# Hardware loops in place of unrolled ones over layers, tiles and expert groups

## The diff under test

On five engines the loop over layers becomes a loop of the engine's own sequencer (`Fori`): the body stands in the program once, the counter is a register, and a branch leads back. SyncE's loop over layers is one of them. The loops over the first three expert tiles (on POOL over all four) and over the groups of a tile become such loops too, nested in it. Wait values and slices that depend on a counter, such as `turn + 1` or `bass.ds(t * SLOTS + g * GRP + s_, 1)`, are then worked out from registers. The loops over the 8 slots, over a tile's two halves and over the steps of the mixer stay unrolled.

```diff
@@ sync @@
-            for l in range(0, depth):
+            with sp.Fori(0, depth) as l:
@@ tensor @@
-            for l in range(0, depth):
+            with pe.Fori(0, depth) as l:
...
-                        for g in range(g0, g1):
+                        with pe.Fori(g0, g1) as g:
...
-                for t in range(0, TT - 1):
+                with pe.Fori(0, TT - 1) as t:
@@ scalar @@
-            for l in range(0, depth):
+            with act.Fori(0, depth) as l:
...
-                        for g in range(g0, g1):
+                        with act.Fori(g0, g1) as g:
...
-                for t in range(0, TT - 1):
+                with act.Fori(0, TT - 1) as t:
@@ vector @@
-            for l in range(0, depth):
+            with dve.Fori(0, depth) as l:
...
-                        for g in range(g0, g1):
+                        with dve.Fori(g0, g1) as g:
...
-                for t in range(0, TT - 1):
+                with dve.Fori(0, TT - 1) as t:
@@ gpsimd @@
-            for l in range(0, depth):
+            with pool.Fori(0, depth) as l:
...
-                for t in range(0, TT):
+                with pool.Fori(0, TT) as t:
...
-                        for g in range(part * NGRP // 2, (part + 1) * NGRP // 2):
+                        with pool.Fori(part * NGRP // 2, (part + 1) * NGRP // 2) as g:
```

## The program it belongs to

```python
for l in range(DEPTH):                                  # DEPTH = 2
    ...
    y_a = _gla(...); y_b = _dsa(...); y_c = _rwkv7(...)
    merged = g_a * (y_a @ w_branch[l, 0]) + g_b * (y_b @ w_branch[l, 1]) + g_c * (y_c @ w_branch[l, 2])
    x = x + gt_m * (merged @ w_out[l])
    h2 = _rms(x, g_norm_ffn[l]) * (1.0 + sc_f) + sh_f
    x = x + gt_f * _peer(h2, peer_w_q[l], peer_keys[l], peer_u[l], peer_v[l])
return _rms(x, g_final)

def block(xb):                                          # _peer, for 128 tokens
    ...
    top_s, pos = lax.top_k(cand, PEER_TOPK)
    e_idx = jnp.take_along_axis(cand_idx, pos, axis=-1)
    gate = jax.nn.softmax(top_s, axis=-1)
    u_sel = u[e_idx]
    v_sel = v[e_idx]
    act = jax.nn.gelu(jnp.einsum('thkd,td->thk', u_sel, xb))
    return jnp.einsum('thk,thkd->td', gate * act, v_sel)
```

## The kernel as it stood

| | |
|---|---|
| median of 3 runs | 4995.67 us (4993.49 to 5002.27) |
| profiled execution, its own time | 5002.27 us |
| profiled execution, span | 5000.5 us |
| instructions in the span | 46222 |
| PE / DVE / POOL / ACT busy | 82% / 52% / 42% / 30% |
| granted TensorE clock, mean | 0.935 |
| instruction queues | 261 packets, 2.95 MB |
| chain that ended last | PE 25%, POOL 21%, issue 19%, DVE 13%, DMA 9% |

### Profiler output for the unedited kernel

How to read it: one execution, slowest core, us unless ns; L and a number is a source line. 1 busy time by engine, 2 the same in 40 slices (tenths; PEclk the granted TensorE clock), 3 DMA queues, 4 the chain that set the end, 5 groups by cost and what they waited for, 6 DMA issues and landing times.

```text
span 5000.5 us, 46222 instructions
## 1 busy us (share of the span) xinstructions
PE 4085.7 (82%) x12452; PEld 1976.0 (40%) x12452; DVE 2612.1 (52%) x5380; ACT 1478.2 (30%) x4170; POOL 2093.2 (42%) x2276
## 2 busy tenths in 40 slices
PE   5699999996777777787777999999877777877776
PEld 2387444553333233232234864454532332322222
DVE  6843235147656656654467422351566566566444
ACT  2121231213333333333312122221233333333333
POOL 4622000005666656666555210000066666666664
PEclk8899999998999899999978999999999989999999
DMA  6300111128999999999952001111299999999997
GB/s 225 109 1 1 43 63 64 59 74 345 404 386 393 388 391 392 392 402 415 385 198 76 1 1 56 56 59 59 101 372 404 381 397 383 397 401 387 403 409 316
DMA packets 223813, 1223.86 MB, mean 245 GB/s; under 512 B 18240, under 2 KB 59840, under 8 KB 89024
## 3 DMA queue, kind: packets, MB, share of 16 engines
q0 software_dynamic: 147456, 1073.81, 53.5%
q1 hardware_dynamic: 76096, 147.10, 8.4%
HBM read 1218.74 MB, written 2.10 MB: 244 GB/s over the span
## 4 chain that ended last, share of the span: by engine, by line
PE 25%; POOL 21%; issue 19%; DVE 13%; DMA 9%; PEld 5%; ACT 3%; DVEq 2%; PEldq 2%; POOLq 1%; ACTq 0%; SPq 0%
POOL reg L1777 14%; DMA reg<-uv,e_ic 7%; POOL e_ic L1774 7%; PE bank L888 4%; PE bank L567 3%; PE bank L456 3%; PEld bank L456 3%; PE bank L821 2%; PE bank L558 2%; DVE reg L1677 2%; DVE reg L1590 2%; DVE reg L1585 2%; PEld bank L749 1%; PE bank L649 1%; PE bank L630 1%
## 5 line engine op out<-in xcount | busy, mean ns | idle before, releaser
L888 PE MATMUL bank<-reg,hT 128*128 128x512 f32 x4096 | 2022.5, 637 | 616.7 <-ACT hT L1195 616.2
L1677 DVE CUSTOM_DVE_ANT_0 reg<-reg 128x1024 f32<-128x1024 f32 x1024 | 1256.4, 1227 | 1041.1 <-DMA reg<-uv,e_ic 963.7
L1777 POOL DMA_INDIRECT reg<-uv,e_ic x1024 | 1202.4, 1174 | 852.7 <-POOL e_ic L1774 757.8
L888 PEld LDWEIGHTS bank<-reg,hT 128*128 128x128 f32 x4096 | 773.0, 200 | 1863.6 <-ACT hT L1195 1103.8
L1774 POOL COPY e_ic<-e_idx 128x1 uint32<-128x1 uint32 x1024 | 496.3, 485 | 1462.6 <-DVEq L1655 1282.4
L1189 ACT ACTIVATE reg<-reg 128x1 f32<-128x1 f32 x1024 | 207.3, 202 | 1501.4 <-DVEq L1678 1501.4
L456 PE MATMUL bank<-hT,reg 128*128 128x512 f32 x1120 | 497.3, 598 | 8.2 <-issue 6.3
L1195 ACT ACTIVATE hT<-con,reg 128x128 f32<-128x128 f32 x1024 | 411.1, 401 | 72.3 <-issue 2.3
L456 PEld LDWEIGHTS bank<-hT,reg 128*128 128x128 f32 x1120 | 211.8, 191 | 283.6 <-issue 283.6
L1191 ACT ACTIVATE reg<-reg 128x1 f32<-128x1 f32 x1024 | 301.5, 294 | 71.7 <-issue 1.7
L1755 POOL TENSOR_TENSOR reg<-reg,con 128x512 f32<-128x512 f32 x112 | 140.8, 1270 | 392.7 <-ACTq L1014 223.1
(11 more groups left out here) (257 smaller groups left out, 3748.5 us busy)
## 6 DMA issues: line engine op xcount, KB each, us to landing
reg<-w_ada SPq DMA_DIRECT2D x36, 1024.0 KB, 5.2
reg<-w_mac SPq DMA_DIRECT2D x16, 1536.0 KB, 6.4
reg<-w_in SPq DMA_DIRECT2D x10, 2048.0 KB, 8.0
reg<-uv,e_ic POOLq DMA_INDIRECT x1024, 8.6
reg<-w_ada SPq DMA_DIRECT2D x6, 2048.0 KB, 12.1
reg<-w_mb SPq DMA_DIRECT2D x8, 1536.0 KB, 6.5
reg<-w_out SPq DMA_DIRECT2D x4, 2048.0 KB, 7.8
reg<-w_pq SPq DMA_DIRECT2D x4, 2048.0 KB, 7.8
```

Of the source, the lines that this page charges most:

```text
L888: last = mm(acc[j][:, :], e_diag[:, s_, :], e_row[s_][:, D + j * NB:D + (j + 1) * NB], start=False, stop=False)
L1677: V.tensor_tensor_reduce(e_row[s_][:, 0:D], e_row[s_][:, 0:D], e_hc, 1.0, 0.0, ALU.mult, ALU.add, e_dot[:, s_:s_ + 1])
L1777: pool.indirect_dma_start(e_row[s_], None, uv, bass.IndirectOffsetOnAxis(ap=e_ic[:, s_:s_ + 1], axis=0))\
```

## Expected

Expert stages were taken as bound by DMA engines at 0.97, with POOL pacing nearly as tightly; mixers by TensorE and chains between engines. Sum: 4996 + 40 + 10 - 20 = 5026 us, range 4945 to 5190.

## On the chip

Run time went up by 0.96%.

The changed kernel took 5040.49 us (median of 4 runs, 5031.98 to 5042.62) against 4994.58 us: it is slower by some 46 us. Three more runs took 5042.93 to 5050.72 us; over all seven the ratio is 1.0096 with a 95% interval of 1.0079 to 1.0113, which is 39 to 56 us. The profiled execution took 5041.36 us.

The account below looks back on a forecast made before the run.

Parts of the forecast that it names:

- register arithmetic ahead of waits in the mixer: Mixer waits after a drain expose their register steps: 500 exposed waits in the two layers at 0.08 us, +40 us.
- entering, leaving and restarting loops: In the looped engine programs, entering, leaving and restarting loops was estimated to add 10 us.
- a credit of 20 us for POOL's issue gaps: POOL's 36 unexplained issue gaps, 53.4 us, look like late code; a group body that stays loaded drops them, credited -20 us.
- The rival in which 53.4 us are gained: Register steps hidden everywhere and all POOL's gaps on the path: about 4945 us; chance of faster 0.24.
- The tail in which POOL's body is loaded anew at every group: Worse tail: POOL's loop body loaded anew at each of 128 group turns, 1.5 us each, +190 us; chance of slower 0.60.
- POOL's and VectorE's register steps hide within a group: Expert stages: POOL's steps run during a 1.45 us gather, VectorE's during its 963.7 us wait for rows; nothing counted for POOL.

## Review

### Why the time was near the prediction and most of its terms were not

The kernel became 46 us slower where 30 had been forecast (5040.49 against 5026 us). Direction and range held; the terms behind the sum mostly did not, and that the sum came near is in good part luck.

**The main cause.** At the end of an expert tile VectorE's loop over tiles branches back to a body of 601 instructions (846 run in one turn, less seven repeats of a group body of 35), and VectorE stands for 5.4 to 6.2 us, four times in the execution. Nobody covers it: TensorE, ScalarE and, through the row buffers, the gathers wait for the first dot product (POOL's waits for TensorE's release of a buffer rose from 160.9 to 210.9 us). With this one loop unrolled and all else as changed, the kernel took 5014.81 us, so 25.7 of the 46 us came back, and POOL's waits fell to 175.5 us. Branches to short bodies show nothing of the kind: ScalarE's tile body of 168 instructions restarts in 0.20 us, and POOL's tile body of 116 leaves its pace as it was, 2.48 us from copy to copy across the branch. When, on top of that unrolled loop, ScalarE's tile body was lengthened to 716 instructions by unrolling the groups inside it, its branch took 5.22 us in place of 0.20 and the time rose by 20.8 us.

That the engine is waiting for code is the reading that fits. In each of the eight long gaps (four on VectorE, and four on ScalarE with its long body) exactly one packet of 8 KB starts on an instruction queue, 1.6 to 2.0 us before the engine goes on; the trace does not say which engine the packet is for. The Trainium skill, "Runtime: NRT & Kernel Launch", section "Instruction fetch mechanics", says that the instruction memory of most engines is two blocks of 256 instructions, refilled in order, and that a taken branch to a place outside of them has to fetch it first. The traces agree: bodies of 116 and 168 instructions restart in about 0.2 us, bodies of 601 and 716 in 5.0 to 6.2 us; the limit itself was not bracketed more closely.

**Step: register arithmetic ahead of waits in the mixer, +40 us.** This failed. The copy of the first gather (L1774), which follows the mixer, started at 1112.79 us in place of 1108.74 in layer 1, 4.1 us late. In layer 2 it was 24.5 us late (3614.77 against 3590.32), where VectorE's last operation of layer 1 (L1704) had been 21.1 us late (2514.74 against 2493.63), so 3.3 us more. That is some 7 us, not 40, and it holds the branch between the layers too. In the profiled executions of all five kernels with looped mixers the same sum was 7 to 16 us, so chance is in it. Most steps must then run while an engine waits or while queued work executes. The price of 0.04 to 0.12 us came from gaps in a kernel that has no register steps; the steps themselves take 0.04 to 0.17 us on VectorE, so it was of the right size, and the 500 that were counted as exposed were too many.

**Step: entering, leaving and restarting loops, +10 us.** Right in kind, too small. It priced a restart without asking how long the body is. The four restarts of VectorE's tile loop alone are worth 25.7 us. The branch between the layers is long too, 6.15 us on VectorE, and the chain runs through it; but a wait for weights behind it shrank from 11.40 to 7.81 us, and the first gather of layer 2 lost only the 3.3 us that are named above.

**Step: a credit of 20 us for POOL's issue gaps, read as code arriving late.** This failed. With the group body looping in place the gaps were 49.0 us in 35, against 53.4 in 36. The 36 are of three kinds: eight of 3.4 us, one in each tile, which stand in the changed kernel as well; 16 of 0.81 us, which is the ordinary time from an index copy to its gather; and 12 of 1.1 us. Only the last kind is gone, and all the gaps before POOL's gathers together fell from 852.7 to 850.0 us. So at most 3 to 4 us came back, and whether these were code arriving is not shown. The rival in which 53.4 us are gained falls with it. The tail in which POOL's body is loaded anew at every group falls too: none of its 128 group branches was followed by more than 0.11 us.

**Step: POOL's and VectorE's register steps hide within a group.** Right: 2.48 against 2.45 us from copy to copy, and VectorE's wait for rows fell only from 963.7 to 940.8 us. With VectorE's tile loop and all of ScalarE's loops unrolled, but POOL's loops and VectorE's loops over groups kept, the expert tiles of both layers together took 1.6 us more than before.

**Not foreseen: table loads.** ScalarE's loops brought 84 more loads of 1.283 us, mostly two in each turn of a group loop that is entered with another table loaded (the first group of a tile, and the groups behind the softmax). The Trainium skill, "ScalarE activation tables: per-element evaluation and per-set limits", section "Table sets in the compiler and the runtime", says that table loads are placed block by block; the trace agrees, with 42 pairs of loads at the head of group bodies. They cost 107.8 us of ScalarE and nearly no time, since ScalarE's work for one expert is 0.90 us of the 2.48 from copy to copy: with ScalarE's loops unrolled, and so without these loads, the kernel took 5038.98 us. At a tile's start they lie right behind VectorE's gap.

So the sum came near by luck: a cost that was mostly not there (+40, measured 7 to 16) stood in for one that was sized at 10 and measured some 26, while a gain that was mostly not there (-20, measured at most 4) took part of it back. Some 16 us (interval 5 to 25) of the loss remain with both VectorE's tile loop and ScalarE's loops unrolled. In that kernel's profiled execution 9.9 of 13.3 us arise in the mixers and at the branch between the layers; how they divide stays open.

### What to carry to other kernels

Price a hardware loop by the length of its body and by who waits at the branch, not by its register steps: here short bodies restarted in about 0.2 us and their waits against registers hid in the expert stage, while bodies of 601 and 716 instructions stood for 5 to 6 us at each restart. Keep the inner loop whose body is short, and unroll the outer one on the engine that starts the next stage. Restarting it where other work covers the gap may serve as well; no run here tried that. When code becomes a loop, look also for table loads that move into the body.

### What was not expected of the hardware

- A branch back to a long body costs 5.4 to 6.2 us on VectorE (601 instructions) and 5.0 to 5.2 us on ScalarE (716), and in each such gap one 8 KB packet moves on an instruction queue.
- 5669 more instructions, nearly all register and branch work and 12% more in the span, left the two mixers, with the branch between them, only 7 to 16 us longer in five profiled kernels.
- Unrolling ScalarE's loops, which took away 107.8 us of its table loads, moved the time by 1.5 us, within the spread.
